# Second block of a two-block layer on one core: memory attention issued between its weight slots, and the state space heads' decays kept in PSUM with one product per row

**Profile.** How to read it: one execution, slowest core, us unless ns; L and a number is a source line. 1 busy time by engine, 2 the same in 40 slices (tenths; PEclk the granted TensorE clock), 3 DMA queues, 4 the chain that set the end, 5 groups by cost and what they waited for, 6 DMA issues and landing times.

```text
span 1610.2 us, 26679 instructions
## 1 busy us (share of the span) xinstructions
PE 1521.9 (95%) x9646; PEld 1365.4 (85%) x9646; DVE 860.7 (53%) x2089; ACT 752.1 (47%) x1248; POOL 970.6 (60%) x412
## 2 busy tenths in 40 slices
PE   7998999999999999999999999979987997899997
PEld 6677998999998888899999999869866876699996
DVE  4556189999996555422222222265775422165655
ACT  6456444454444455444444444455435453354443
POOL 7446787865542000388888888778530264478885
PEclk9999999999999999999999999999996999999999
DMA  7424566543335666555556566655320153255653
GB/s 248 127 92 134 160 184 224 183 152 108 116 119 157 196 192 191 180 188 189 183 186 191 184 185 192 209 159 172 128 83 22 53 196 105 92 160 184 188 184 117
DMA packets 69200, 254.15 MB, mean 158 GB/s; under 512 B 7744, under 2 KB 8000, under 8 KB 68480
## 3 DMA queue, kind: packets, MB, share of 16 engines
q1 hardware_dynamic: 67104, 244.35, 48.9%
q10 hardware_dynamic: 1584, 6.68, 1.2%
q0 software_dynamic: 432, 2.07, 0.3%
HBM read 249.91 MB, written 3.15 MB: 157 GB/s over the span
## 4 chain that ended last, share of the span: by engine, by line
PE 35%; issue 31%; POOL 25%; DVE 8%; POOLq 1%; ACT 0%; DMA 0%; DVEq 0%; ACTq 0%
POOL w_lo L419 25%; PE bank L450 10%; PE bank L451 10%; PE bank L452 10%; PE bank L845 4%; DVE arena L2119 1%; DVE arena L2116 1%; DVE arena L2118 1%; DVE arena L2117 1%; DVE arena L2187 1%; DVE arena L2185 1%; DVE arena L2188 1%; DVE arena L2115 1%; POOLq L429 0%; POOLq L418 0%
## 5 line engine op out<-in xcount | busy, mean ns | idle before, releaser
L419 POOL TENSOR_TENSOR w_lo<-ring,w_hi 128x1024 fp32r<-128x1024 f32 x403 | 967.7, 2404 | 624.0 <-ACT w_hi L1235 616.3
L1235 ACT CAST w_hi<-ring 128x1024 fp32r<-128x1024 f32 x460 | 482.2, 1050 | 663.6 <-PE bank L452 625.4
L450 PE MATMUL bank<-h_hi,w_hi 128*128 128x256 f32 x1696 | 486.7, 287 | 7.3 <-POOL w_lo L419 2.5
L452 PE MATMUL bank<-h_hi,w_lo 128*128 128x256 f32 x1696 | 480.4, 283 | 0.0
L451 PE MATMUL bank<-h_lo,w_hi 128*128 128x256 f32 x1696 | 480.3, 283 | 0.0
L450 PEld LDWEIGHTS bank<-h_hi,w_hi 128*128 128x128 f32 x1696 | 325.4, 192 | 12.1 <-issue 3.2
L451 PEld LDWEIGHTS bank<-h_lo,w_hi 128*128 128x128 f32 x1696 | 325.6, 192 | 3.4
L452 PEld LDWEIGHTS bank<-h_hi,w_lo 128*128 128x128 f32 x1696 | 325.2, 192 | 0.0
L450 PE MATMUL bank<-w_hi,act_hi 128*128 128x512 f32 x600 | 234.9, 391 | 3.7 <-DVE act_lo L2583 1.4
L451 PE MATMUL bank<-w_lo,act_hi 128*128 128x512 f32 x600 | 234.5, 391 | 0.0
L452 PE MATMUL bank<-w_hi,act_lo 128*128 128x512 f32 x600 | 233.4, 389 | 0.0
(11 more groups left out here) (391 smaller groups left out, 1833.5 us busy)
## 6 DMA issues: line engine op xcount, KB each, us to landing
ring<-weights_in SPq DMA_DIRECT2D x463, 512.0 KB, 3.5
mem_kv<-arena ACTq DMA_DIRECT2D x2, 1024.0 KB, 7.4
arena<-mem_kv ACTq DMA_DIRECT2D x2, 1024.0 KB, 6.1
xres<-x_in SPq DMA_DIRECT2D x2, 512.0 KB, 6.5
arena<-mem_in POOLq DMA_DIRECT2D x1, 1024.0 KB, 8.4
arena<-rows_in ACTq DMA_DIRECT2D x2, 512.0 KB, 4.3
arena<-consts_in POOLq DMA_DIRECT2D x1, 512.0 KB, 10.2
arena<-consts_in ACTq DMA_DIRECT2D x2, 256.0 KB, 5.3
```

What stands on the lines that cost most here:

```text
L419: nc.gpsimd.tensor_tensor(w_lo[:, k, :], ring[:, k, :], w_hi[:, k, :].bitcast(F32), ALU.subtract)\
L450: pe.matmul(out_, a[0], b[0], start=start, stop=False, **kw)
L452: return pe.matmul(out_, a[1], b[0], start=False, stop=stop, **kw)
L1235: nc.scalar.copy(w_hi[:, k, :], ring[:, k, :]).then_inc(s["hi_made"], 1)
```

**Starting point.**

- median of 3 runs: 1613.82 us (1612.12 to 1614.45)
- the profiled execution: 1612.06 us, span 1610.2 us
- PE busy: 1521.9 us, 95% of the span
- PE weight loads busy: 1365.4 us, 85%
- DVE busy: 860.7 us, 53%
- ACT busy: 752.1 us, 47%
- POOL busy: 970.6 us, 60%

**Reference program.**

```python
def segsum_exp(a_cum):
    l = a_cum.shape[-1]
    diff = a_cum[..., :, None] - a_cum[..., None, :]
    mask = jnp.tril(jnp.ones((l, l), dtype=bool))
    return jnp.where(mask, jnp.exp(jnp.where(mask, diff, 0.0)), 0.0)

# in ssd_mixer: a_dt = dt * a, per head
a_cum = jnp.cumsum(a_dt, axis=-1)
decay_in = segsum_exp(a_cum)
cb = jnp.einsum("bclgn,bcsgn->bcgls", cm, bm)
y_diag = jnp.einsum("bcgls,bgecls,bcsgep->bclgep", cb, decay_in, x_dt)

def memory_attention(h, mem_h, wq, wk, wv, wo):
    b, s, _ = h.shape
    q = (h @ wq).reshape(b, s, MEM_HEADS, MEM_HEAD_DIM)
    k = (mem_h @ wk).reshape(b, -1, MEM_HEADS, MEM_HEAD_DIM)
    v = (mem_h @ wv).reshape(b, -1, MEM_HEADS, MEM_HEAD_DIM)
    sc = jnp.einsum("bqhd,bkhd->bhqk", q, k).astype(jnp.float32) * (MEM_HEAD_DIM ** -0.5)
    p = jax.nn.softmax(sc, axis=-1).astype(v.dtype)
    o = jnp.einsum("bhqk,bkhd->bqhd", p, v).reshape(b, s, D_MODEL)
    return o @ wo

# in second_block
x = x + jnp.concatenate([y_ssd, y_mla], axis=-1) @ w_out[l]
x = x + memory_attention(rmsnorm_2(x, norm_memx_w[l]), rmsnorm_2(mem, norm_mem_w[l]), ...)
x = x + conv_ffn(rmsnorm_2(x, norm_ffn_w[l]), ...)
```

**Change tried.** Memory attention: both barriers go. The query slots use two PSUM banks in turn, and scores, transposes and output products of the eight units are issued by a fixed list between the query slots and the first output slots; ACT and DVE get matching lists, in which the rounding of weight slots lies between the units. The exponential stays in PSUM and the scaling writes it to SBUF; transposes and output products have one bank each instead of two. The transposes ahead of the query slots use the banks in another order. State space heads: the cumulative sums are made once as rows (one head per partition), a head's product becomes one broadcast matmul of depth 16 instead of two of depth 128, clip and exponential work in PSUM in place, and weighing reads PSUM and writes SBUF; the product of head h+2 is issued after head h's output products rather than before the up unit, and the clip runs one head ahead instead of two.

```diff
+MEMX_AT = [(0, 0), (1, 0), (4, 0), (5, 0), (6, 0), (7, 0), (2, 0), (3, 0)]
...
+    row_t=(25088, 25344), cum_t=(25344, 25600), gain_row=(30720, 31744), seg=(27648, 29696), dts=(29696, 30208), lat_sq=(31232, 31744), lat_hi=(22528, 23808), lat_lo=(23808, 25088),
...
                                start=(i == 0), stop=(i == t))
+        for i in range(TT):
+            mm = pe.matmul(bank[0:SH, 7, T:2 * T], adt[:, i, :], tri[:, i, :], start=(i == 0), stop=(i == 1))
         mm.then_inc(s["cum_done"], 1)
...
     if h >= 2:
-        pe.wait_ge(s["seg_clipped"], 2 * (h - 1))
-    for j in range(TT):
-        mm = pe.matmul(bank[:, 4 + h % 2, 0:T], adt[:, j, h:h + 1].to_broadcast([P, P]), tri[:, j, :],
-                       start=(j == 0), stop=(j == 1))
-    mm.then_inc(s["seg_sum"], 1)
+        pe.wait_ge(s["seg_weighed"], 2 * (h - 1))
+    pe.matmul(bank[:, 4 + h % 2, 0:T], ident[0:SH, h:h + 1].to_broadcast([SH, P]), area("cum_t")[0:SH, :],
+              start=True, stop=True).then_inc(s["seg_sum"], 1)
 
 seg_sum(0)
 seg_sum(1)
 pe.wait_ge(s["cb_masked"], SG)
 for h in range(SH):
-    if h + 2 < SH:
-        seg_sum(h + 2)
     if 3 + h < len(UP):
         up(3 + h)
     pe.wait_ge(s["seg_weighed"], 2 * (h + 1))
...
               start=True, stop=False)
     pe.matmul(bank[:, 2 + h // 8, lo:lo + 64], seg[:, h % 4, 2 * P:3 * P], xdt[:, 1, h * 64:(h + 1) * 64],
               start=False, stop=True).then_inc(s["ssd_out"], 1)
+    if h + 2 < SH:
+        seg_sum(h + 2)
 
 def qk_turn(i, to):
 
...
-begin(pe, 1)
+raw_turn("norm_memx", USE["w_out_2"], MEMX_AT)
 xunits = [(h, t) for h in range(4) for t in range(TT)]
+qa, qd = COPY["mem_q"]
+
+def mem_q(j):
+    n = STEP["mem_q"] + j
+    if j >= 2 and j % 2 == 0:
+        pe.wait_ge(s["copied_act"], qa + (j - 2) // 2 + 1)
+    elif j >= 2:
+        pe.wait_ge(s["copied_dve"], qd + (j - 2) // 2 + 1)
+    wait_slot(pe, n)
+    for k in range(KD):
+        if j == 0:
+            low("norm_memx", k)
+        mm = product(bank[:, j % 2, 0:T], both(w_parts, every, n % NS, slice(k * P, (k + 1) * P)),
+                     both(h_t, every, k, slice(0, T)), start=(k == 0), stop=(k == KD - 1))
+    mm.then_inc(s["spent"], 1)
 
 def mem_scores(u):
     h, t = xunits[u]
+    pe.wait_ge(s["copied_act"], qa + h + 1)
+    pe.wait_ge(s["copied_dve"], qd + h + 1)
     if u >= 2:
-        pe.wait_ge(s["mem_exp"], u - 1)
+        pe.wait_ge(s["mem_scaled"], u - 1)
     for k in range(2):
-        mm = pe.matmul(bank[:, u % 2, 0:T], mq_t[:, 2 * h + k, t * P:(t + 1) * P], mk_t[:, 2 * h + k, :],
+        mm = pe.matmul(bank[:, 4 + u % 2, 0:T], mq_t[:, 2 * h + k, t * P:(t + 1) * P], mk_t[:, 2 * h + k, :],
                        start=(k == 0), stop=(k == 1))
     mm.then_inc(s["mem_scores"], 1)
 
 def mem_turn(u):
     pe.wait_ge(s["mem_scaled"], u + 1)
-    if u >= 2:
-        pe.wait_ge(s["mem_t_copied"], u - 1)
+    if u:
+        pe.wait_ge(s["mem_t_copied"], u)
     for k in range(2):
-        mm = pe.transpose(bank[:, 2 + u % 2, k * P:(k + 1) * P], e_x[:, u % 2, k * P:(k + 1) * P], ident)
+        mm = pe.transpose(bank[:, 6, k * P:(k + 1) * P], e_x[:, u % 2, k * P:(k + 1) * P], ident)
     mm.then_inc(s["mem_turned"], 1)
 
+def mem_out(h):
+    pe.wait_ge(s["mem_t_copied"], 2 * h + 2)
+    if h:
+        pe.wait_ge(s["mem_out_copied"], h)
+    for e in range(2):
+        for k in range(2):
+            mm = pe.matmul(bank[:, 7, e * T:(e + 1) * T], mv[:, k, h * T + e * P:h * T + (e + 1) * P],
+                           et_x[:, h % 2, k, :], start=(k == 0), stop=(k == 1))
+    mm.then_inc(s["mem_out"], 1)
+
+def mem_o(k):
+    n = STEP["mem_o"] + k
+    if k == 0:
+        pe.wait_ge(s["copied_act"], qa + 4)
+        pe.wait_ge(s["copied_dve"], qd + 4)
+    wait_slot(pe, n)
+    pe.wait_ge(s["mem_out_copied"], k // 2 + 1)
+    for t in range(TT):
+        for h in range(2):
+            mm = product(bank[:, 2 * t + h, :], both(m_t, every, k, slice(t * P, (t + 1) * P)),
+                         both(w_parts, every, n % NS, slice(h * 512, (h + 1) * 512)),
+                         start=(k == 0), stop=(k == KD - 1))
+        if k == KD - 1 and t == 0:
+            mm.then_inc(s["residual_half"], 1)
+    mm.then_inc(s["spent"], 1)
+
+mem_q(0)
+mem_q(1)
+mem_q(2)
 pe.wait_ge(s["mem_kv_loaded"], 32)
 mem_scores(0)
+mem_q(3)
 mem_scores(1)
+mem_q(4)
 mem_turn(0)
-for u, (h, t) in enumerate(xunits):
-    if u + 2 < len(xunits):
-        mem_scores(u + 2)
-    if u + 1 < len(xunits):
-        mem_turn(u + 1)
-    if t == 1:
-        pe.wait_ge(s["mem_t_copied"], u + 1)
-        if h >= 2:
-            pe.wait_ge(s["mem_out_copied"], h - 1)
-        for e in range(2):
-            for k in range(2):
-                mm = pe.matmul(bank[:, 4 + h % 2, e * T:(e + 1) * T],
-                               mv[:, k, h * T + e * P:h * T + (e + 1) * P], et_x[:, h % 2, k, :],
-                               start=(k == 0), stop=(k == 1))
-        mm.then_inc(s["mem_out"], 1)
-end(pe)
-
-begin(pe, 2)
-into_residual("mem_o", [h_t], KD)
+mem_scores(2)
+mem_q(5)
+mem_turn(1)
+mem_scores(3)
+mem_out(0)
+mem_q(6)
+mem_turn(2)
+mem_scores(4)
+mem_q(7)
+mem_turn(3)
+mem_scores(5)
+mem_out(1)
+mem_turn(4)
+mem_scores(6)
+mem_o(0)
+mem_turn(5)
+mem_scores(7)
+mem_o(1)
+mem_out(2)
+mem_turn(6)
+mem_o(2)
+mem_turn(7)
+mem_o(3)
+mem_out(3)
+for k in range(4, KD):
+    mem_o(k)
 raw_turn("norm_ffn", USE["mem_o"], RAW_AT)
 F = STEP["ffn"]
 U2 = 2
...
 up_copied(0)
 for h in range(SH):
     act.wait_ge(s["seg_clipped"], 2 * (h + 1))
-    nc.scalar.activation(seg[:, h % 4, 0:3 * P], seg[:, h % 4, 0:3 * P], ACT.Exp).then_inc(s["seg_exp"], 1)
+    b = bank[:, 4 + h % 2, 0:3 * P]
+    nc.scalar.activation(b, b, ACT.Exp).then_inc(s["seg_exp"], 1)
     if h in UP_END:
         up_copied(UP_END[h])
     if h == 14:
...
-
-begin(act, 1)
+
+def q_copied(j):
+    act.wait_ge(s["spent"], STEP["mem_q"] + j + 1)
+    nc.scalar.copy(mq_t[:, j, :], bank[:, j % 2, 0:T]).then_inc(s["copied_act"], 1)
+
 def mem_exp(u):
     act.wait_ge(s["mem_shift"], u + 1)
-    if u >= 2:
-        act.wait_ge(s["mem_turned"], u - 1)
-    nc.scalar.activation(e_x[:, u % 2, :], bank[:, u % 2, 0:T], ACT.Exp, bias=sm[:, u % 2, 0:1],
-                         scale=late[:, 2 + u % 2:3 + u % 2], accum_out=sm[:, u % 2, 1:2]).then_inc(s["mem_exp"], 1)
-
-mem_exp(0)
-for u in range(8):
+    b = bank[:, 4 + u % 2, 0:T]
+    nc.scalar.activation(b, b, ACT.Exp, bias=sm[:, u % 2, 0:1], scale=late[:, 2 + u % 2:3 + u % 2],
+                         accum_out=sm[:, u % 2, 1:2]).then_inc(s["mem_exp"], 1)
+
+def t_copied(u):
     h, t = u // 2, u % 2
-    if u + 1 < 8:
-        mem_exp(u + 1)
     act.wait_ge(s["mem_turned"], u + 1)
     if h >= 2:
         act.wait_ge(s["mem_out"], h - 1)
     nc.scalar.copy(et_x[:, h % 2, :, t * P:(t + 1) * P],
-                   bank[:, 2 + u % 2, 0:T].rearrange("p (k q) -> p k q", q=P)).then_inc(s["mem_t_copied"], 1)
-    if t == 1:
-        act.wait_ge(s["mem_out"], h + 1)
-        nc.scalar.copy(h_t[0][:, 2 * h:2 * h + 2, :], bank[:, 4 + h % 2, :].rearrange("p (e t) -> p e t", e=2))\
-            .then_inc(s["mem_hi_made"], 1)
-end(act)
-begin(act, 2)
+                   bank[:, 6, 0:T].rearrange("p (k q) -> p k q", q=P)).then_inc(s["mem_t_copied"], 1)
+
+def out_hi(h):
+    act.wait_ge(s["mem_out"], h + 1)
+    nc.scalar.copy(m_t[0][:, 2 * h:2 * h + 2, :], bank[:, 7, :].rearrange("p (e t) -> p e t", e=2))\
+        .then_inc(s["mem_hi_made"], 1)
+
+Q, O = STEP["mem_q"] + NS, STEP["mem_o"] + NS
+hi_parts(Q + 1)
+q_copied(0)
+hi_parts(Q + 3)
+q_copied(2)
+mem_exp(0)
+hi_parts(Q + 4)
+mem_exp(1)
+hi_parts(Q + 5)
+q_copied(4)
+t_copied(0)
+mem_exp(2)
+hi_parts(Q + 6)
+t_copied(1)
+mem_exp(3)
+out_hi(0)
+hi_parts(Q + 7)
+q_copied(6)
+t_copied(2)
+mem_exp(4)
+hi_parts(Q + 8)
+t_copied(3)
+mem_exp(5)
+out_hi(1)
+t_copied(4)
+mem_exp(6)
+hi_parts(O + 1)
+t_copied(5)
+mem_exp(7)
 nc.scalar.activation(warm[:, 3:4], ident[:, 0:1], ACT.Sqrt)
-hi_parts(STEP["mem_o"] + KD - 1 + NS)
+hi_parts(O + 2)
+out_hi(2)
+t_copied(6)
...
 by_head = lambda a: a.rearrange("p (h c) -> p h c", c=64)
 dve.wait_ge(s["cum_done"], 1)
-v.tensor_copy(dts[:, 64:96], bank[:, 7, 0:32]).then_inc(s["cum_copied"], 1)
+v.tensor_copy(dts[:, 64:96], bank[:, 7, 0:32])
+v.tensor_copy(area("cum_t")[0:SH, :], bank[0:SH, 7, T:2 * T]).then_inc(s["cum_copied"], 1)
 dve.wait_ge(s["turned_out_act"], TURN["xs"][1] + 2)
 dve.wait_ge(s["turned_out_dve"], TURN["xs"][2] + 2)
 for t in range(TT):
...
 
 def clip(h):
     dve.wait_ge(s["seg_sum"], h + 1)
+    b = bank[:, 4 + h % 2, :]
+    for st in (1, 0):
+        if st == 0:
+            dve.wait_ge(s["seg_clipped"], 2 * h + 1)
+        v.tensor_scalar(b[:, 2 * P * st:2 * P * st + (2 - st) * P], b[:, st * P:T],
+                        dts[:, 64 + st * 16 + h:65 + st * 16 + h], 0.0, ALU.subtract, ALU.min)\
+            .then_inc(s["seg_clipped"], 1)
+
+def weigh(h):
+    dve.wait_ge(s["seg_exp"], h + 1)
     if h >= 4:
```

(148 more changed lines are left out.)

2 lines of the change are left out of this document (removed).

**After the run.** Change in run time: -1.1%.

The changed kernel took 1595.38 us (median of 4, 1592.82 to 1597.01), the kernel before 1612.97 us (median of 4, 1610.07 to 1614.45) on the same chip. The ratio is 0.9888, 95% interval 0.9872 to 0.9903: faster by 18 us. The profiled execution took 1597.01 us with a span of 1595.2 us.

What follows compares the result with a forecast made beforehand. TensorE was taken to pace the kernel over the whole span, but to wait in both changed stretches. 1614 - 16 (memory attention) - 7 (state space heads) = 1591 us, range 1582 to 1602.

Steps and rivals of the forecast that it cites:

- About 21 us of waiting can be covered by the weight slots: Memory attention: of about 36 us without weight work, about 21 are waits that weight slots of 2.9 us can cover.
- 16 us off: Memory attention: about 21 us of covered waiting, less about 5 us of waits that stay, takes 16 us off.
- Seven or eight places at 0.5 to 1 us, about 5 us in all: Memory attention: output products waiting for a copy behind a weight rounding keep about 5 us of waits.
- A pair's first weighing reads PSUM now and should not be slowed: State space heads: weighing of 2.04 us beside POOL's low part, 0.62 alone, is no longer slowed; TensorE stops waiting.
- The change takes 0.37 us a head off TensorE: State space heads: half of the broadcast product, 0.37 us a head, goes from TensorE.
- 7 us off over seven pairs: State space heads: 0.5 to 1 us a pair stays, nothing at the two last heads; 7 us over seven pairs.
- under 1: State space heads: the extra sums and the wait between the clips cost under 1 us.
- The feared loss by the shorter lead of the clip: State space heads: clip one head ahead exposes VectorE to the exponential's latency; in the slower case 0.3 us lost per head.
- Every slot waits for a softmax step: 1622 us: Rival, memory attention: fixed lists make slots wait for softmax, heads lose 0.3 us each; about 1622 us, slower at 0.04.

Runs made afterwards that it cites:

- lists in sequence: Changed kernel with memory attention's query slots, units and output slots issued one list after another, new order of steps kept: 1599.34 us, ratio 0.9926 to the kernel before.
- lists in sequence in the old order: Changed kernel with all query slots, all units, then all output slots, and the kernel before's order of steps within units: 1611.48 us, ratio 1.0002.

**Why the prediction of 1591 us came close, and which of its steps were wrong.**

**The main cause.** Memory attention's stretch, residual sum to residual sum, fell from 86.1 to 69.2 us, and the larger part of this, 9 to 12 us, is reached by the order of the units' steps on the engines alone, without any weight slot laid between the units. The new order alone, put into the kernel before with its barriers and banks, took the stretch to 74.2 us and the whole kernel from 1611.44 to 1601.98 us (ratio 0.9940, 0.9916 to 0.9963); the stretch with the old order was 86.1 us in one trace and 83.4 us in another. Taking the order back from a kernel that had the other changes of memory attention but no interleaving raised it from 76.7 to 87.3 us. TensorE alternated scores and transposes alike in both orders. But the old VectorE list put a unit's scaling behind the next unit's maximum, and the old ScalarE list put the exponential after a finished head behind the rounding of that head's output. Each engine runs its list in order, so the eight transposes waited 11.2 us together for scalings that could have been done earlier; with the new order they waited 1.9 us. The slots laid between the units, with the barriers gone, took 5.0 us more off. No run laid them between units in the old order, so how much they would have covered by themselves stays open.

**"About 21 us of waiting can be covered by the weight slots."** This step failed. The prediction subtracted TensorE's work at full speed, 15 us, from a stretch of 36 us and called the rest waiting for cover. TensorE really waited 13.1 us between the first scores and the first output slot; the rest was its own work, part of it at the lower of its two clocks (granted clock 0.85 over 35.2 us; eight records of output products 3.37 us instead of 1.99). With the order repaired the phase had 5.7 us of waits and a granted clock of 1.00. Interleaving, together with the barriers' end and the changed banks, then had 5.0 us left to give against the order alone (74.2 to 69.2), of which the waits at the two barriers, 0.56 and 1.45 us, are a part; against lists in sequence without barriers it gave 7.5 us (76.7 to 69.2).

**"16 us off" for memory attention.** The size held, by luck in good part: 16.9 us in the traces, and 0.98% (about 16 us) with this part alone. The waits it meant to cover were 8 us fewer than it counted, and the new order, for which it had no term, reaches 9 to 12 us without any cover, part of it by the granted clock. With the old order, a kernel without barriers and interleaving took 87.3 us over the stretch and was no faster than the kernel before, though it had the heads' part (ratio 1.0002, 0.9985 to 1.0019).

**"Seven or eight places at 0.5 to 1 us, about 5 us in all" for what waits would stay.** The total was 3.0 us and lay elsewhere. The output products waited only twice, 0.38 us each. The larger wait, 2.24 us, was at the third query slot, where two banks in turn let TensorE catch up with ScalarE, busy with a table load and roundings. With four banks the stretch fell to 66.2 us.

**"A pair's first weighing reads PSUM now and should not be slowed."** Right, and it is the cause of the heads' gain: five of the sixteen heads had a weighing of 2.0 us before, none after (0.62 us), TensorE's wait of 0.84 us for it is gone, and a pair went from 7.42 to 6.22 us. With clip, exponential and weighing back in SBUF and the rest as changed, 2.0 us returned in four heads, two pairs took 8.5 and 9.3 us, the stage 57.1 us for 51.6, and the kernel was 5.5 us slower by the medians (ratios 0.9933 and 0.9888). The Trainium skill, "SBUF — State Buffer", section "Who interferes with whom", says that a VectorE instruction with two SBUF inputs contends with a GpSimd instruction that reads SBUF, and that one with at most one SBUF input, outside the two-port modes, does not. The traces agree: 2.04 us beside GpSimd's low part and 0.62 us without it, and 0.62 us beside a low part too (1189.70 us, with the low part from 1188.82 to 1191.35) once one input was in PSUM.

**"The change takes 0.37 us a head off TensorE."** This step failed. The prediction priced the saving at half of the 0.73 us between the old product's start and the next one's, but behind the single product of depth 16 the stream goes on no sooner: from a head's last small product to the next up unit it is 0.94 us with it and 0.95 us with two products of depth 128. At a pair's other product TensorE waits right behind for the up-projection's copy, 0.50 us with one product and 0.20 us with two. With the two products put back a pair took 6.31 us for 6.22, the stage 50.9 us, between the 49.2 and 51.6 us of kernels with one product, and the kernel 1591.46 us.

**"7 us off over seven pairs."** The runs bound this term but do not settle it. In the changed kernel's profile five intervals of two or three heads gained 1.1 to 1.3 us each, the last four heads lost 0.9 us, and the stage took 51.6 us for 56.7. In three other traces the same code took 49.2 us, with a higher granted clock at its end. The cumulative sum as rows cost 1.1 us ahead of it, where the prediction had under 1. That makes 4.0 to 6.4 us net. With this part alone the kernel had a ratio of 0.9965 (0.9948 to 0.9983), a gain of 2.7 to 8.4 us; the changed kernel's 0.9888 beside the 0.9902 of memory attention's part alone is inside the intervals. The feared loss by the shorter lead of the clip does not show: at a pair's first weighing VectorE waited 0.5 to 0.6 us for the exponential, 0.68 us before. No run put the longer lead back alone.

**The whole.** 1595.38 us was measured, 4 us above the forecast and inside the range of 1582 to 1602. The forecast took 23 us off; the kernel lost 17.6, and it started at 1612.97 us beside the run above, not at 1614. With memory attention's term at its size, the shortfall lies in the heads' term and in stretches that the prediction had no term for. One of these shows in the profiled run: 3.0 us more in the stage of the output weights, whose code did not change. TensorE waited 1.95 us there for a late slot and then ran matmuls 0.43 us apart for 0.23. That stage took 101.4 to 105.7 us over ten traces, 101.4 to 103.0 in the three with the old heads and 101.9 to 105.7 in the seven with the new. Whether heads that end sooner make its weights late, or chance does, stays open.

**"Every slot waits for a softmax step: 1622 us."** This rival did not come about: after the query slots' 2.24 us, TensorE waited 0.76 us in all until the last output slot.

**What to carry to other kernels.**

Before laying other work into a latency-bound stretch, read what each in-order engine has ahead of the step that a unit waits for. Here TensorE's own list of scores and transposes was fine. Keeping a unit's scaling right behind its shift, and the next exponential ahead of an output's rounding, with the output products one step earlier, gave 9 to 12 us, more than the interleaving gave on top. Take idle time from the waits in the trace, not as length minus work at full speed; the difference may be the same work at a lower clock. A halved instruction gives time only where the next one starts sooner for it: read the spacing of starts on both sides, not the instruction's own duration.

**What the runs showed of the hardware.**

- The granted clock fell without a long pause. In the attention phase of the kernel before no wait of TensorE was over 1.86 us, yet the granted clock was 0.85 over 35.2 us, that is, part of it at 1.2 GHz, the rest at 2.4: 1.00 up to 1356 us, 0.50 from 1358 to 1362, 1.00 from 1364 to 1380. Before the first fall TensorE had waited 1.32 and 1.22 us, with 1.3 us of work between. With 5.7 us of waits in 23.2 us it was 1.00, and with the lists in sequence in the old order 0.77 over 37.4 us. The Trainium skill, "TensorE: Matmul & The Clock Gate", section "What's actually happening", names these two levels as the only ones; the spacing of 0.43 or 0.23 us between equal matmuls of the output weights agrees.
- The state space heads took 51.63 us in two of the traces with the same heads' code and 49.21 to 49.25 us in three others. The granted clock was 0.92 over it in the first two and 0.97 in the others. Single profiles of unchanged code therefore differ by 2 to 3 us, as much as the heads' whole gain is uncertain by.
- A broadcast product of depth 16 (two records) was passed no faster than two of depth 128 (four records): 0.94 and 0.95 us from the product ahead of them to the one behind, though the records' durations are 0.69 and 1.08 us.
